# Two key units begun in the opening, the second modulation spread over three stages, and loads issued across a barrier

### What is the reference?

```python
# per layer (here one): x is 512 tokens x 2048, ctx is 256 tokens x 2048, all f32
sh1, sc1, g1, sh2, sc2, g2 = split(silu(c) @ w_ada + b_ada, 6)
h  = rmsnorm(x, norm1_g) * (1 + sc1) + sh1          # hc likewise, from ctx
parts = split(h @ w_in)                              # hgrn2: q, f_fwd, f_bwd, i, g; attention: q, k, v
hg = hgrn2_mixer(parts[:5], cparts[:5], ...)         # 8 heads, two directions, decays from both f
da = diff_attention(parts[5:], cparts[5:], lam, ...) # 8 heads; keys of 512 + 256 tokens
x = x + g1 * (concat(hg, da) @ w_out)
x = x + g2 * peer(rmsnorm(x, norm2_g) * (1 + sc2) + sh2, w_query, sub_keys, u, v)   # 16384 experts, top 16
return rmsnorm(x, final_norm_g)
```

### What was edited?

Four things are changed together. Key units 16 and 17 (heads 0 and 1) run their first halves in the opening and their second halves in four new steps at the head of the gate stage, accumulating in banks of the scores and of the M tile; they are then copied out, kept in DRAM and read back in the key stage. The gate stage runs units 18 and 19 in their old place, and the key stage has units 20 to 23 alone, with a head's rotation every second step and the gate lights in steps 12 to 18. The second modulation has six wide groups in the gate stage, one in the key stage and one in the value stage. The first light weights, wide weights and floor rows of the gate stage are loaded from the opening, into places of stages that are no longer needed, with no barrier between.

```diff
-OPENING_UNITS = 2
-GATE_UNITS = 18
+AHEAD = (2 * HEADS, 2 * HEADS + 1)
+OPENING = [0, 1]
+GATE_ORDER = list(range(2, 2 * HEADS)) + [2 * HEADS + 2, 2 * HEADS + 3]
+KEY_FIRST = 2 * HEADS + 4
...
+    lat, ctx = (k.ahead_lat[n % 2], k.ahead_ctx[n % 2]) if ahead else (k.kb[n % 2], k.kc[:, 0:CTX])
...
+        if ready is not None:
+            pe.wait_ge(ready, 2 * kt + 2)
...
-STEPS_AT = {8 * q + 13 + u: (q, u) for q in range(3) for u in range(2)}
+STEPS_AT = {11: (0, 0), 13: (0, 1), 19: (1, 0), 21: (1, 1), 23: (0, AHEAD[0]), 25: (1, AHEAD[0]), 27: (0, AHEAD[1]), 29: (2, 1)}
...
+            sp.wait_ge(z["mod_used"], 30)
+            for d, name in ((MIN, "floor_min"), (MAJ, "floor_maj")):
+                sp.dma_start(k.floor[d][:], dram[name].to_broadcast([P, NEAR])).then_inc(k.floor_in, 16)
+            for l in range(LIGHT_STAGES):
+                load_light(sp, k, dram, l)
+            for i in range(len(k.st)):
+                WIDE_GATES.load(sp, dram, None, k.st, k.st_in, k.bias, k.bias_in, i)
...
             turn_row(MOD1_CHUNKS - 1)
+            step(2, 0)
+            step(1, AHEAD[1])
             step(3, 0)
             step(3, 1)
...
+def gate_step(b):
+
+    return (AHEAD[(b - FIRST_STEP) // 2], 2 + b % 2) if b < 0 else (GATE_ORDER[b // 4], b % 4)
...
-WIDE_GATES = Wide(0, 5, (2, 2, 2, 2, 2, 2, 1, 1, 1, 1, 0, 0))
+WIDE_GATES = Wide(0, 6, (2, 2, 2, 2, 2, 2, 2, 2, 0, 0))
...
+            def take_ahead(j):
+
+                act.wait_ge(kz["used"], done_with(AHEAD[1]))
+                to = (turned[:], lev[:].rearrange("p l d n -> p (l d n)"))[j]
+                a(to[:, SEQ:TOK], k.ahead_ctx[j], ACT.Copy)
+                a(to[:, 0:SEQ], k.ahead_lat[j], ACT.Copy).then_inc(z["ahead"], 1)
+                act.wait_ge(z["ahead"], j + 1)
+                act.dma_start(dram["keys"][j], to).then_inc(z["key_out"], 16)
...
-KEY_STEPS = 4 * (HEAD_UNITS - GATE_UNITS)
+KEY_STEPS = 4 * (HEAD_UNITS - KEY_FIRST)
 KEYS = 4
-ROTATED_AT = {2: 0, 4: 1, 6: 2, 9: 3, 13: 4, 17: 5, 21: 6, 24: 7}
+ROTATED_AT = {2: 0, 4: 1, 6: 2, 8: 3, 10: 4, 12: 5, 14: 6, 16: 7}
...
-GATE_LIGHTS_AT = {23: range(0, 2), 24: range(2, 7), 25: range(7, 12), 26: range(12, GATE_LIGHTS)}
+GATE_LIGHTS_AT = {12: (0,), 13: (1,), 14: (2, 3), 15: (4, 5, 6, 7), 16: (8, 9, 10), 17: (11, 12, 13), 18: (14, 15)}
...
-WIDE_KEYS = Wide(WIDE_GATES.groups, 3, (3, 3, 3, 3, 2, 2, 0, 0))
+WIDE_KEYS = Wide(WIDE_GATES.groups, 1, (0, 2, 2, 2, 2, 2, 2, 2, 1, 1, 0, 0))
...
+WIDE_SUMS = Wide(WIDE_KEYS.first + WIDE_KEYS.groups, 1, (2,) * 8 + (0, 0))
...
+                for n in wide.at(i):
+                    wide.product(nc, dve, k, z, st, s_a, wacc, bias, z["bias_in"], n)
```

More of the change, by code:

```diff
@@ L76, in with_context @@
 def with_context(n):
[L78 to L81 removed]
+    return sum(kind_of(m) != "min" for m in IN_BANKS[:IN_BANKS.index(n)])
+HALVES = [(n, j) for j in range(2) for n in OPENING + list(AHEAD)] + [(n, j) for n in IN_BANKS[len(OPENING):] for j in range(2)]
 HALF = UNIT // 2
@@ L131, in quarter_of_unit @@
         pe.wait_ge(k.z["lo"], m + 1)
-    if q == 0 and n >= 2:
-        pe.wait_ge(k.z["kb_read"], n - 1)
+    if q == 0 and place >= 2:
+        pe.wait_ge(k.z["kb_read"], place - 1)
     if kind_of(n) == "min":
@@ L145, in quarter_of_unit @@
     if kind_of(n) != "min":
-        if q == 0 and with_context(n):
+        if q == 0 and not ahead and with_context(n):
             pe.wait_ge(k.z["kc_read"], with_context(n))
@@ L149, in quarter_of_unit @@
             w = slice(kt % 8 * P, (kt % 8 + 1) * P)
-            mm(ctx, hi[:, w], k.h_hi[:, kt, SEQ:TOK], start=kt == 0, stop=False)
-            mm(ctx, hi[:, w], k.h_lo[:, kt, SEQ:TOK], start=False, stop=False)
-            last = mm(ctx, lo[:, w], k.h_hi[:, kt, SEQ:TOK], start=False, stop=kt == KT - 1)
+            mm(ctx, hi[:, w], k.h_hi[:, kt, SEQ:TOK], start=opens and kt == 0, stop=False, skip_group_check=ahead)
+            mm(ctx, hi[:, w], k.h_lo[:, kt, SEQ:TOK], start=False, stop=False, skip_group_check=ahead)
+            last = mm(ctx, lo[:, w], k.h_hi[:, kt, SEQ:TOK], start=False, stop=kt == KT - 1, skip_group_check=ahead)
     if q % 2:
@@ L175, in summed_at @@
         half = s - (len(self.pattern) - 2)
-        return [(j, half)] if j < self.groups and half >= 0 else []
+        return [(j, half)] if 0 <= j < self.groups and half >= 0 else []
     def load(self, sp, dram, z, st, st_in, bias, bias_in, i):
@@ L226, in opening @@
         kz = k.z
-        stage = [sb(f"ada_stage{s}", [P, UNIT]) for s in range(STAGES)]
+        assert nc.sbuf_base == k.stage_place
+        places = [sb(f"ada_stage{s}", [P, UNIT]) for s in range(STAGES)]
+        stage = [places[(s - 2) % STAGES] for s in range(STAGES)]
         square = [sb(f"squares{s}", [P, TOK]) for s in range(2)]
@@ L473, in gates_and_weights @@
         V = S[:, 0:(LEVELS + 1) * OWN]
-        names = ("const_in floor_in whole turn turned turned_out own row l_used fold t_read silu sig f1 f2 lf zero near cum eb kx qx qi key kd x ex diag ab far far_read lv pr col "
-                 "acc mod_sum mod_row mod_stored bias_in share_out")
+        names = ("const_in whole turn turned turned_out own row fold t_read silu sig f1 f2 lf zero near cum eb kx qx qi key kd x ex diag ab far far_read lv pr col "
+                 "acc mod_sum mod_row mod_stored share_out ahead key_out")
         z = {n: sem("p2_" + n) for n in names.split()}
-        s_l, s_a = ([sem(f"p2_{n}{s}") for s in range(w)] for n, w in (("light_in", LIGHT_STAGES), ("ada2_in", len(st))))
+        s_l, s_a = k.light_in, k.st_in
         block = ctx.enter_context(nc.Block())
@@ L484, in _ @@
         def _(sp):
[L485 to L488, removed]
             def load_wide(b):
                 for i in wide.at(b):
-                    wide.load(sp, dram, z, st, s_a, bias, z["bias_in"], i)
+                    if i >= len(st):
+                        wide.load(sp, dram, z, st, s_a, bias, k.bias_in, i)
             def store_share(h):
@@ L792, in light_unit @@
                     pe.wait_ge(z["own"], 1)
+                    pe.wait_ge(z["ahead"], len(AHEAD))
                 elif l % 8 == 0:
@@ L839, in turn_tokens @@
                     pe.wait_ge(z["turned"], t)
+                else:
+                    pe.wait_ge(z["ahead"], len(AHEAD))
                 if h:
@@ L918, in keys_and_weights @@
         kz, wide = k.z, WIDE_KEYS
-        key = [k.keep] + [sb(f"da_key{s}", [P, TOK]) for s in range(1, KEYS)]
+        key = [sb(f"da_key{s}", [P, TOK]) for s in range(KEYS - 1)]
+        key.insert(len(AHEAD), k.keep)
         perm, cos, sin, dup = sb("rope_perm", [P, P]), sb("rope_cos", [P, SEQ]), sb("rope_sin", [P, SEQ]), sb("twice_identity2", [P, OWN])
@@ L927, in keys_and_weights @@
         qa, dan, S, R, T, M = k.da_query, k.da_gain, k.S, k.R, k.T, k.M
-        lights = [k.raw[s] for s in SPARE] + st
+        lights = st + [k.raw[s] for s in SPARE]
         qcos = rot
@@ L952, in _ @@
             sp.dma_start(dan[:], dram["da_subln_g"]).then_inc(z["lam_in"], 16)
+            for j in range(len(AHEAD)):
+                sp.dma_start(key[j][:], dram["keys"][j]).then_inc(z["key_in"], 16)
             load_wide(0)
@@ L960, in _ @@
                 load_wide(b + 1)
+                if b == 11:
+                    sp.wait_ge(z["acc"], 17 * wide.groups)
+                    for l in range(len(st)):
+                        load_gate_light(l)
+                if b == KEY_STEPS - 4:
+                    for l in range(len(lights), len(lights) + len(st)):
+                        load_gate_light(l)
                 if b == KEY_STEPS - 3:
                     sp.wait_ge(kz["used"], len(HALVES) - 2)
-                    for l in range(len(SPARE)):
+                    for l in range(len(st), len(lights)):
                         load_gate_light(l)
-            sp.wait_ge(z["acc"], 17 * wide.groups)
-            for l in range(len(SPARE), GATE_LIGHTS):
-                if l >= len(lights):
-                    sp.wait_ge(z["l_used"], l - len(lights) + 1)
+            for l in range(len(lights) + len(st), 2 * len(lights)):
                 load_gate_light(l)
-                if l == len(lights) + 2:
-                    sp.wait_ge(z["own"], 1)
-                    sp.wait_ge(kz["used"], len(HALVES))
-                    for kt in range(TURNED_STAGES):
-                        load_turned(sp, k, dram, kt)
+            sp.wait_ge(z["own"], 1)
+            sp.wait_ge(kz["used"], len(HALVES))
+            for kt in range(TURNED_STAGES):
+                load_turned(sp, k, dram, kt)
+            for l in range(2 * len(lights), GATE_LIGHTS):
+                load_gate_light(l)
             sp.wait_ge(z["at_in"], 16 * HEADS)
@@ L1136, in rotated @@
             def rotated(h):
[L1137 removed]
+                key_ready(pe, h)
                 if h:
@@ L1197 @@
 VALUE_STAGES = 4
+WIDE_SUMS = Wide(WIDE_KEYS.first + WIDE_KEYS.groups, 1, (2,) * 8 + (0, 0))
+assert WIDE_SUMS.first + WIDE_SUMS.groups == 4 * D // WIDE
+LATE = 12
```

(27 more changed lines are left out.)

182 lines of the change are left out of this document (115 added, 67 removed).

### What does the profiler show before the change?

The page is one execution under the profiler, slowest core; times in us unless marked ns, Lnnn a source line. Parts: engine busy times, 40 slices in busy tenths (PEclk is TensorE's granted clock), DMA queues, the critical chain, the costliest instruction groups (busy, mean ns, idle before and its releaser), DMA issues. The chain is left out here.

```text
span 1439.9 us, 14231 instructions; the slowest of 8 cores (1420.5 to 1439.9 us)
## 1 busy us (share of the span) xinstructions
PE 872.4 (61%) x4506; PEld 598.0 (42%) x4506; DVE 773.4 (54%) x1013; ACT 299.4 (21%) x482; POOL 442.1 (31%) x414
## 2 busy tenths in 40 slices
PE   0578579988998888798869999997410000000005
PEld 0135446766676767585627888723100000000001
DVE  4243248566755862755622300023398897777776
ACT  4221415434442441221123321112000000000001
POOL 0000143345323531210100000000447687676750
PEclk9677789999999999898989999988755555555555
DMA  8998387867788534765767459399999999999994
GB/s 269 325 341 280 91 259 238 273 226 217 231 253 259 169 116 142 248 212 183 240 201 236 146 181 314 123 322 348 330 340 347 330 343 331 344 344 330 344 334 160
DMA packets 82297, 371.44 MB, mean 258 GB/s; under 512 B 10264, under 2 KB 17240, under 8 KB 56688
## 3 DMA queue, kind: packets, MB, share of 16 engines
q1 hardware_dynamic: 60304, 228.41, 49.1%
q0 software_dynamic: 18432, 134.23, 27.3%
q10 hardware_dynamic: 3488, 7.90, 1.4%
HBM read 360.51 MB, written 9.99 MB: 257 GB/s over the span
## 5 line engine op out<-in xcount | busy, mean ns | idle before, releaser
L1495 POOL DMA_INDIRECT ring<-in_u,expert x64 | 117.4, 1835 | 347.6 <-PE p_rows L1566 282.1
L1615 PE MATMUL p_rows<-x_own,twice_identity 64*64 64x512 f32 x8 | 7.8, 1081 | 355.6 <-DVE h L1747 355.6
L142 PE MATMUL p_unit<-h_hi,unit_high 128*128 128x512 f32 x384 | 171.4, 446 | 11.2 <-DVE h_lo L369 6.1
L1712 DVE SCALAR_TENSOR_TENSOR mod_scale<-ring,h 128x2048 f32<-128x2048 f32 x64 | 146.7, 2292 | 34.4 <-DMA ring<-in_u,expert 29.6
L143 PE MATMUL p_unit<-h_lo,unit_high 128*128 128x512 f32 x384 | 157.7, 411 | 0.0
L144 PE MATMUL p_unit<-h_hi,unit_low 128*128 128x512 f32 x384 | 157.0, 409 | 0.0
L1495 POOL DMA_INDIRECT ring<-in_v,expert x64 | 139.2, 2174 | 57.0 <-DVE mod_gate L1747 18.3
L1615 PEld LDWEIGHTS p_rows<-x_own,twice_identity 64*64 64x64 f32 x8 | 1.1, 202 | 361.1 <-issue 361.1
L199 DVE SCALAR_TENSOR_TENSOR mod_acc<-ada,c_act,mod_acc 128x1024 f32<-128x1024 f32 x75 | 108.9, 1452 | 23.0 <-DMA ada<-in_w_ada 19.8
L121 DVE TENSOR_TENSOR unit_low<-unit_raw,unit_high 128x1024 fp32r<-128x1024 f32 x48 | 62.4, 1301 | 95.7 <-ACT unit_high L113 95.6
L142 PEld LDWEIGHTS p_unit<-h_hi,unit_high 128*128 128x128 f32 x384 | 78.1, 203 | 66.9 <-issue 52.5
(11 more groups left out here) (308 smaller groups left out, 1745.1 us busy)
## 6 DMA issues: line engine op xcount, KB each, us to landing
ada<-in_w_ada SPq DMA_DIRECT2D x80, 512.0 KB, 7.8
ada_stage<-in_w_ada SPq DMA_DIRECT2D x32, 1024.0 KB, 16.5
unit_raw<-in_w_head SPq DMA_DIRECT2D x48, 512.0 KB, 8.0
light<-in_w_light SPq DMA_DIRECT2D x32, 512.0 KB, 6.8
value_weights<-in_w_iv SPq DMA_DIRECT2D x32, 512.0 KB, 5.5
ring<-in_w_out SPq DMA_DIRECT2D x16, 1024.0 KB, 11.5
ring<-in_w_query SPq DMA_DIRECT2D x16, 1024.0 KB, 31.8
ada_0b<-in_w_ada SPq DMA_DIRECT2D x16, 512.0 KB, 4.9
```

The costliest lines, as they stand in the source:

```text
L142: mm(dst, hi[:, w], tok(k.h_hi, kt), start=kt == 0, stop=False)
L1495: nc.gpsimd.indirect_dma_start(ring[row_place(n)][:], None, dram[table], bass.IndirectOffsetOnAxis(expert[:, pick:pick + 1], 0)).then_inc( ...
L1712: v.scalar_tensor_tensor(products[:], ring[row_place(pick)][:], 1.0, h2[:], ALU.mult, ALU.mult, accum_out=pre[:, pick:pick + 1]).then_inc( ...
```

### How long did it take before?

| | before |
|---|---|
| time, median of three | 1447.75 us |
| profiled execution | 1441.8 us |
| its span, slowest core | 1439.9 us |
| PE, DVE, ACT, POOL busy | 872.4, 773.4, 299.4, 442.1 us |
| DMA queues, mean over the span | 258 GB/s |

### What was predicted before the run?

The prediction took TensorE to set the pace up to the value stage except where starved, then transfers for the experts. Key stage -43, gate stage +4, opening +6 and value stage +3 gave -30, about 1417 us, range 1396 to 1438.

### Did it help?

The kernel now needs 0.83% less time.

The changed kernel takes 1434.33 us (median of nine runs, 1430.62 to 1478.93) against 1447.53 us for the kernel before in the same runs: a ratio of 0.9917, 95% interval 0.9892 to 0.9942. One slow execution of each kernel (1478.93 and 1490.18 us) is left out of the ratio. The change is 13 us faster where 30 were forecast. The direction was right; more than half of the gain went missing.

The account below looks back on a forecast made before the run.

Parts of the forecast that it names:

- Two key units fewer, 2 x 15 us, and two wide groups fewer, 13 us: Key stage: moving out two of six units saves 30 us; fewer wide products and spread gate lights save 13: -43.
- One more wide group in the gate stage costs 9 us.: Gate stage: 16 more products on a VectorE already busy for 23.67 of 35 us add 9 us.
- The second halves of the two key units cost the gate stage 15 us.: Gate stage: the moved second halves of two key units add 15 us.
- The early loads bring 20 us.: Gate stage: early loads save 20 us of the waits of 16.9 us (VectorE) and 12.6 us (TensorE).
- Opening +6.: Opening: 15 us of matmuls against 12.7 us idle, half a megabyte more and a longer tail add 6 us.
- The rival: Opening matmul bound at low clock, its 15 us costing 20; with other stages' costs about 1471 us; chance of slower 0.06.
- Value stage +3, since new products stand ahead of the token splits.: Value stage: matmuls are packed (40.00 of 40 us), so products ahead of the token splits only delay them: +3 us.
- The experts start earlier by the sum.: After the value stage: experts run at the transfers' pace and start earlier by the summed saving.

### Why the prediction had the direction right and the size wrong

The forecast was 1417 us, 30 us faster. The kernel took 1434.33 us, 13 us faster (ratio 0.9917, 0.9892 to 0.9942). By stages, as means over the cores: opening +3.5 us, gate stage +22.4, key stage -58.5, value stage +19.9, the rest -0.9. That 1434 us lies inside the stated range of 1396 to 1438 is in part luck: the key stage saved 15.5 us more than forecast, and the gate and value stages took 18.4 and 16.9 us more.

**Main cause.** The gain is the key stage, which fell from 199.3 to 140.8 us when two of its six key units and two of its three wide groups of the second modulation left it. More than half of that was given back by the wide groups in their new places, and their price is the step of the forecast that failed: it had 9 us for the one in the gate stage and 3 for the one in the value stage. With the sixth group of the gate stage left out and the other five in the old spacing, the gate stage fell from 412.9 to 394.3 us, 18.6 us; with 15 of the 16 products and loads of the value stage's group left out, the first half of that stage fell from 102.6 to 88.4 us, 14.2 us. Together 32.8 us, where the forecast had 12; the two were not left out in one run.

**"Two key units fewer, 2 x 15 us, and two wide groups fewer, 13 us" (key stage -43).** Right in kind and too small: -58.5 us. TensorE's busy time in the stage fell by 40.3 us (164.8 to 124.5) for 200 matmuls fewer, 192 of them of the two units, and its idle time by 18.1 us (34.4 to 16.3); among the waits, that for the rows of the gate lights fell from 10.0 us to none and that for rotated keys from 15.2 to 3.7. The rows of the trace before had given 14 to 18 us for a unit, the 18 from the key stage itself and the 14 from the value stage, and the forecast took 15. How the rest divides between units, groups and the spread gate lights was not measured.

**"One more wide group in the gate stage costs 9 us."** This step was off by half: 18.6 us. Two things were changed with it, and the forecast priced one. With five groups in the new dense spacing the stage lasted 403.1 us, against 394.3 in the old one, so the spacing (a group every 10 steps, not every 12) took 8.8 us, all of it idle time of TensorE, and the sixth group itself 9.8. The reason given was load on VectorE, and the runs don't bear it out. With 15 of the 16 products of the sixth group done on 8 of 1024 columns the stage stayed at 411.4 us, and with its loads cut to 64 columns at 414.0 us, so neither the vector work nor the bytes alone set the price of the sixth group; cutting both together was not tried. What sets about half of the 18.6 us is where TensorE must wait in its own order: with every sum two steps later in that order (and a second accumulator to allow it), and nothing left out, the waits for the accumulators (22.3 us) vanished and the stage fell by 9.5 us to 403.4. In the changed kernel there are five such waits of up to 7.6 us, and the unit matmuls that follow, which need nothing of the sum, stand behind them. The Trainium skill, in "TensorE: Matmul & The Clock Gate", part 2, says that matmuls stay in program order and only weight loads are pulled ahead; the trace agrees. The forecast read the busy share of VectorE (23.67 of 35 us) as the measure of what fits, when the trace before already had 15.5 us in five waits for mod_acc. Of the other half about 7 us are busy time of TensorE (356.0 us without the sixth group, 363.1 with it and the later sums), of which four more matmuls of sums make 3; the rest is open.

**"The second halves of the two key units cost the gate stage 15 us."** Too high: with 72 of their 96 matmuls left out the stage went from 412.9 to 411.1 us, and two runs of the same chip with this stage untouched had 413.9 and 418.5, so the 72 cost at most about 7 us where the price per matmul gives 11. On the four cores that kept their clock TensorE's busy time fell by 11.2 us, just the price, and its idle time rose by 10.9 us: the matmuls stand at the head of the stage, where TensorE otherwise waits for transfers and splits, and mostly fill time that was lost anyway. The price taken from full stretches was right for busy time and wrong for the length of the stage.

**"The early loads bring 20 us."** About half: with floor rows, first light weights and first wide weights loaded behind the barrier again, the gate stage lasted 423.6 us, 10.7 more, and the kernel's ratio was 0.9983. Waits of two engines at the same moment (16.9 us on VectorE, 12.6 us on TensorE) had been treated as nearly additive. With the added group left out the stage is 3.8 us longer than before the change (394.3 against 390.5); since the early loads bring 10.7, the new head costs about 14.5 us by estimate, give or take the 6 us by which equal stages scatter, of which the matmuls are a part. The rest (copies of the keys, their way to DRAM, a megabyte of unit weights, four steps of splits) was not taken apart.

**"Opening +6."** +3.5 us. The rival, that it becomes matmul bound at its low clock, didn't come about: with 48 more matmuls between 70 and 140 us its busy time stayed at 57 us (57.3 before, 57.2 after), and the granted clock of its second half rose from 0.73 to 0.96.

**"Value stage +3, since new products stand ahead of the token splits."** The direction was argued rightly and the term mis-sized: +19.6 us in the first half. With 15 of the group's 16 products and loads left out 14.2 us of it went. Three smaller changes show the parts, which overlap: 12 of its loads on 64 columns -10.7 us, products on 8 columns -5.6 us, turned tokens issued ahead of wide weights -4.9 us. The bytes weigh most; the transfer share was 0.86 to 1.03 from 735 to 790 us in most stretches. The forecast had read the packed matmuls of this stage but not when its transfers arrive: 2 MB of value weights and 1.5 MB of attention weights open the stage, and the wide loads were put between them and the turned tokens that the matmuls need next.

**"The experts start earlier by the sum."** Right: the last stage kept its length (504.8 and 503.9 us).

### What carries over to other kernels?

Price moved work at the place it goes to: three quarters of two units' matmuls at the head of a transfer-starved stage cost 11 us of busy time here and gave back as much idle time, and a sixth group of vector products, in a stage whose VectorE looked two thirds busy, cost twice what was forecast, in part since the engine that sums the group takes its work in order and waits for it. When a periodic result is summed by the engine that sets the pace, look in the waits for that sum first, and give it slack in the order before adding to its rate. In a queue shared by urgent and patient loads, look at what each load waits for, and not at the bytes alone.

### What did the runs show of the hardware?

In the run without three quarters of the key units' matmuls, the granted clock stood flat at 0.81 on cores 2 to 5, while cores 0, 1 and 6 had 0.96 or more in the same stretch and core 7 had 0.91. The view of stretches, core 1 first and core 2 below:

```profile
225.00:265.00 40.00, 38.88 (x206) 28.28 (x204) 31.71 (x52) 19.75 (x30) 18.70 (x26) 1.00 0.84 265
...
225.00:265.00 40.00, 40.00 (x196) 30.19 (x195) 28.57 (x49) 18.20 (x27) 17.27 (x26) 0.81 0.75 249
```

TensorE had been busy for the whole 40 us on core 2, so this isn't the lower level of 1.2 GHz (0.50) that the value stage of the changed kernel shows after 5 us with 0.69 us of work. The Trainium skill, in "TensorE: Matmul & The Clock Gate", part 1, section "Seeing it yourself", states a peak-current limit that takes a whole die to 13/16 of the clock. The value agrees (0.81); the extent doesn't, as two cores of each die were held and two were not, and here the measurement decides. In four other profiled executions just two cores were held, at 0.79 to 0.81 in the same stretch, with the other two of their die at 0.91 or more: cores 0 and 1 where the turned tokens were issued first, 2 and 3 where the value group was left out and where products were narrowed, 6 and 7 where the sums came later. The gate stage of the four cores that weren't held lasted 410.7 us, against 411.1 us for the same four in the changed kernel.

In the opening the clock moved the useful way: 48 more matmuls between 70 and 140 us cost no busy time, as the granted clock was higher with them (0.96 against 0.73 from 105 to 140 us on the profiled core, 0.95 to 1.00 against 0.70 to 0.81 on all eight). The opening as a whole still grew by 3.5 us.
